# Output products of three mixers evict ahead of the weight splits, with other pooling, order and width of the norm sums

## What was changed

- In `plain`, and in the last product of MLA, VectorE adds the units 3 to 7 to the residual before it splits a further unit; before, units 5 to 7 were taken after a split. The ScalarE order for the last units becomes split, squares, split, squares.
- GpSimd adds seven tiles, not six, for the norms of mla, gla and conv. The att norm keeps six.
- In `sums`, for every norm, `acc2` is multiplied after the last tile of `y` and just ahead of the last tile of squares; it was second.
- For norms over 96-token blocks (ffn2, conv, ffn3) the ones operand has 64 columns instead of 128.
- `gla_o` opens with three units side by side, `conv_out` with two; both had four. The `keep_busy(9)` ahead of `conv_out` goes.

```diff
-        pooled_of = {name: 7 if name.startswith("ffn") else 6 for name in LN}
+        pooled_of = {name: 6 if name == "att" else 7 for name in LN}
...
@@ scalar @@
+            def plain(phase, k, cw):
+                for i in range(3):
+                    hi_next(BASE[phase] + i)
+                for i in range(KD):
+                    if i >= 3:
+                        hi_next(BASE[phase] + i)
+                    squares(k, [i], cw)
...
@@ vector @@
-                        ahead = i >= 5
-                            if ahead:
-                                lo_next(u - back)
...
+            def plain(phase, k, cw):
+                for i in range(3):
+                    lo_next(BASE[phase] + i)
+                for i in range(KD):
+                    u = BASE[phase] + i
+                    dve.wait_ge(unit_done, u + 1)
+                    residual(k, i, u % BANKS, cw)
+                    if i >= 3:
+                        lo_next(u)
...
             for i in range(8):
-                if i >= 5:
-                    lo_next(u + i)
                 dve.wait_ge(unit_done, u + i + 1)
                 dve.wait_ge(part_ready, i + 1)
                 nc.vector.tensor_tensor(y[:, i, TOK], y[:, i, TOK], ps[:, MLA_O_BANK[i % 4], 0:SEQ], ALU.add).then_inc(y_ready, 1)
-                if 3 <= i < 5:
+                if i >= 3:
                     lo_next(u + i)
...
@@ tensor, sums @@
+                n_ones = P // 2 if rows < P else P
...
-                        ins = nc.tensor.matmul(ps[0:rows, bank, base + j * P:base + (j + 1) * P], src[:, at:at + rows], ones[:, :],
+                        ins = nc.tensor.matmul(ps[0:rows, bank, base + j * P:base + j * P + n_ones], src[:, at:at + rows], ones[:, 0:n_ones],
...
+                def pooled_squares():
+                    pe.wait_ge(sums_ready, 2 * k + 2)
+                    column(1, acc2, sum_place(cw)[0] != 6)
+
                 pe.wait_ge(sums_ready, 2 * k + 1)
-                column(0, acc1, True, pooled == KD)
-                pe.wait_ge(sums_ready, 2 * k + 2)
-                ins = column(1, acc2, fresh, pooled == KD)
+                column(0, acc1, True)
                 for n in range(pooled, KD):
                     pe.wait_ge(y_ready, KD * k + n + 1)
                     column(0, y[:, n, :], False, n == KD - 1)
+                    if n == KD - 1:
+                        pooled_squares()
                     pe.wait_ge(sq_ready, KD * k + n + 1)
                     ins = column(1, sq[:, n, :], False, n == KD - 1)
...
-            def wide(phase, cw, k, h_count):
-                opening(phase, cw, h_hi, h_lo, h_split, h_count - KD, 4)
-                for i in range(4, 8):
+            def wide(phase, cw, k, h_count, n_units):
+                opening(phase, cw, h_hi, h_lo, h_split, h_count - KD, n_units)
+                for i in range(n_units, 8):
                     u = BASE[phase] + i
-                    pe.wait_ge(y_ready, KD * k + i - 3)
+                    if i >= 4:
+                        pe.wait_ge(y_ready, KD * k + i - 3)
                     whole(cw, h_hi, h_lo)(u, u % BANKS, i, i // 2, i % BANKS)
-                stats(k, cw, 6)
+                stats(k, cw, 7)
...
-            stats(LN["mla"], TOK, 6)
+            stats(LN["mla"], TOK, 7)
...
-            wide("gla_o", TOK, LN["gla"], H_SPLIT["ffn1"])
+            wide("gla_o", TOK, LN["gla"], H_SPLIT["ffn1"], 3)
...
-            keep_busy(9)
-            wide("conv_out", slice(0, T), LN["conv"], H_SPLIT["ffn3"])
+            wide("conv_out", slice(0, T), LN["conv"], H_SPLIT["ffn3"], 2)
```

More of the change, by code:

```diff
@@ L543, in split_p @@
                     nc.scalar.activation(b_hi[:, n, TOK], p_raw[:, n, :], ACT.Copy).then_inc(p_hi, 1)
-            def plain(phase, k, cw, per=1):
-                early = 3 if per == 1 else 0
-                for i in range(early):
+            def plain(phase, k, cw):
+                for i in range(3):
                     hi_next(BASE[phase] + i)
-                last = dict(PHASES)[phase] - 1
-                for i in range(last + 1):
-                    if early <= i < last or i == last and per > 1:
+                for i in range(KD):
+                    if i >= 3:
                         hi_next(BASE[phase] + i)
[L554 to L557, removed]
+                    squares(k, [i], cw)
             act.dma_start(par[:, :], params).then_inc(in_par, 16)
@@ L1100, in split_p @@
                                             ALU.subtract).then_inc(p_split, 1)
[L1102 to L1105, removed]
+            def plain(phase, k, cw):
+                for i in range(3):
                     lo_next(BASE[phase] + i)
-                for i in range(n_units):
+                for i in range(KD):
                     u = BASE[phase] + i
-                    if i % per == per - 1:
-                        ahead = i >= 5
-                        for back in reversed(range(per)):
-                            if ahead:
-                                lo_next(u - back)
[L1114 to L1119, removed]
+                    dve.wait_ge(unit_done, u + 1)
+                    residual(k, i, u % BANKS, cw)
+                    if i >= 3:
+                        lo_next(u)
             nc.vector.memset(ones[:, :], 1.0).then_inc(zeroed, 1)
@@ L1476, in column @@
                     for j, (at, _) in enumerate(blocks):
-                        ins = nc.tensor.matmul(ps[0:rows, bank, base + j * P:base + (j + 1) * P], src[:, at:at + rows], ones[:, :],
+                        ins = nc.tensor.matmul(ps[0:rows, bank, base + j * P:base + j * P + n_ones], src[:, at:at + rows], ones[:, 0:n_ones],
                                                start=first and j == 0, stop=last, skip_group_check=True)
                     return ins
-                fresh = sum_place(cw)[0] != 6
+                def pooled_squares():
+                    pe.wait_ge(sums_ready, 2 * k + 2)
+                    column(1, acc2, sum_place(cw)[0] != 6)
                 pe.wait_ge(sums_ready, 2 * k + 1)
-                column(0, acc1, True, pooled == KD)
-                pe.wait_ge(sums_ready, 2 * k + 2)
-                ins = column(1, acc2, fresh, pooled == KD)
+                column(0, acc1, True)
                 for n in range(pooled, KD):
```

## The computation

```python
x = layer_norm(DN_ALPHA * x + m, ln1_g[i], ln1_b[i])              # m: MLA or GLA mixer
x = layer_norm(DN_ALPHA * x + conv_ffn(x, ...), ln2_g[i], ln2_b[i])
...
h = layer_norm_2(ALPHA * h + 0.5 * swiglu(h, wg, wu, wd), g, b)
h = layer_norm_2(ALPHA * h + mix, g, b)                           # short_conv or attention
...
mu = jnp.mean(xf, -1, keepdims=True)
var = jnp.mean(jnp.square(xf - mu), -1, keepdims=True)
y = (xf - mu) * lax.rsqrt(var + EPS) * g + b
```

## The kernel as it stood

| | before |
|---|---|
| time of the profiled execution | 1806.16 us |
| its span | 1804.3 us |
| PE busy | 1777.8 us (99%) |
| DVE busy | 1135.4 us (63%) |
| ACT busy | 970.1 us (54%) |
| POOL busy | 116.7 us (6%) |
| granted TensorE clock, mean | 0.997 |
| share of the chain that ended last: PE, DVE, ACT, POOL | 91%, 4%, 2%, 1% |

### One profiled run, no edit

The page is one execution under the profiler, slowest core; times in us unless marked ns, Lnnn a source line. Parts: engine busy times, 40 slices in busy tenths (PEclk is TensorE's granted clock), DMA queues, the critical chain, the costliest instruction groups (busy, mean ns, idle before and its releaser), DMA issues.

```text
span 1804.3 us, 33061 instructions
## 1 busy us (share of the span) xinstructions
PE 1777.8 (99%) x14206; PEld 1742.3 (97%) x14206; DVE 1135.4 (63%) x1835; ACT 970.1 (54%) x1530; POOL 116.7 (6%) x120
## 2 busy tenths in 40 slices
PE   8999999999999999999999999999999999999998
PEld 8999999997899999999999999999999999899998
DVE  6676888565579875655547655554555555765554
ACT  6665766465367664654435455443554444764443
POOL 1001000110020001000011020001100002020002
PEclk9999999999999999999999999999999999999999
DMA  6434455544335555455554535555455554245552
GB/s 214 141 106 152 160 187 186 187 167 151 117 140 200 185 186 185 141 198 173 173 177 146 175 122 190 172 174 176 149 170 170 184 186 160 94 151 188 187 188 94
DMA packets 85041, 297.76 MB, mean 165 GB/s; under 512 B 10496, under 2 KB 13440, under 8 KB 84896
## 3 DMA queue, kind: packets, MB, share of 16 engines
q1 hardware_dynamic: 82400, 294.16, 48.6%
q10 hardware_dynamic: 2496, 1.49, 0.3%
HBM read 294.57 MB, written 1.05 MB: 164 GB/s over the span
## 4 chain that ended last, share of the span: by engine, by line
PE 91%; DVE 4%; ACT 2%; POOL 1%; issue 1%; DMA 1%; ACTq 0%; SPq 0%; DVEq 0%; POOLq 0%
PE ps L1430 29%; PE ps L1432 28%; PE ps L1431 28%; PE ps L1477 1%; POOL acc L853 1%; DVE w_lo L877 1%; DMA raw<-stream 1%; DVE y L913 1%; PE ps L1664 1%; PE ps L1666 1%; ACT w_hi L407 1%; PE ps L1863 0%; DVE y L925 0%; PE ps L1872 0%; ACT a_hi L449 0%
## 5 line engine op out<-in xcount | busy, mean ns | idle before, releaser
L877 DVE TENSOR_TENSOR w_lo<-raw,w_hi 128x1024 fp32r<-128x1024 f32 x557 | 690.8, 1249 | 362.1 <-ACT w_hi L407 236.4
L407 ACT ACTIVATE w_hi<-raw 128x1024 fp32r<-128x1024 f32 x557 | 580.0, 1050 | 182.6 <-DMA raw<-stream 159.3
L1430 PE MATMUL ps<-a_hi,w_hi 128*128 128x256 f32 (+1 forms) x2336 | 668.1, 286 | 8.4 <-DVE a_lo L940 3.6
L1432 PE MATMUL ps<-a_hi,w_lo 128*128 128x256 f32 (+1 forms) x2336 | 663.0, 284 | 0.0
L1431 PE MATMUL ps<-a_lo,w_hi 128*128 128x256 f32 (+1 forms) x2336 | 662.4, 284 | 0.0
L1430 PEld LDWEIGHTS ps<-a_hi,w_hi 128*128 128x128 f32 x2336 | 441.6, 189 | 12.8 <-issue 5.1
L1432 PEld LDWEIGHTS ps<-a_hi,w_lo 128*128 128x128 f32 x2336 | 442.0, 189 | 0.0
L1431 PEld LDWEIGHTS ps<-a_lo,w_hi 128*128 128x128 f32 x2336 | 440.0, 188 | 0.5
L1430 PE MATMUL ps<-h_hi,w_hi 128*128 128x256 f32 (+1 forms) x1376 | 390.9, 284 | 1.4 <-DVE w_lo L877 0.7
L1432 PE MATMUL ps<-h_hi,w_lo 128*128 128x256 f32 (+1 forms) x1376 | 389.3, 283 | 0.0
L1431 PE MATMUL ps<-h_lo,w_hi 128*128 128x256 f32 (+1 forms) x1376 | 388.7, 282 | 0.0
(11 more groups left out here) (230 smaller groups left out, 1479.5 us busy)
## 6 DMA issues: line engine op xcount, KB each, us to landing
raw<-stream SPq DMA_DIRECT2D x557, 512.0 KB, 3.3
x<-xT SPq DMA_DIRECT2D x1, 1024.0 KB, 6.9
out<-x SPq DMA_DIRECT2D x8, 128.0 KB, 1.7
work<-pT ACTq DMA_DIRECT2D x2, 256.0 KB, 2.7
par<-params ACTq DMA_DIRECT2D x1, 283.5 KB, 4.5
tmp<-causal ACTq DMA_DIRECT2D x1, 208.0 KB, 2.5
con<-consts ACTq DMA_DIRECT2D x1, 194.5 KB, 6.4
tmp<-pos ACTq DMA_DIRECT2D x1, 128.0 KB, 15.0
```

The source lines that it names most:

```text
L407: nc.scalar.activation(w_hi[:, u % SLOTS, :], raw[:, u % SLOTS, :], ACT.Copy).then_inc(w_hi_ready, 1)
L877: nc.vector.tensor_tensor(w_lo[:, u % SLOTS, :], raw[:, u % SLOTS, :], w_hi[:, u % SLOTS, :].bitcast(F32), ALU.subtract).then_inc(w_lo_rea ...
L1430: nc.tensor.matmul(dst, wh, xh, start=first, stop=False, skip_group_check=True)
L1432: return nc.tensor.matmul(dst, wl, xh, start=False, stop=last, skip_group_check=True)
```

## Expected

The prediction took TensorE, busy 99% of the span, as the bound. Its terms summed to minus 7.3 us, giving 1799.1; it predicted 1799.2 us, with a range from 1796.5 to 1802.3.

## On the chip

The kernel needs nearly the same time, 0.3% less.

| | before | changed |
|---|---|---|
| median of nine runs each | 1805.77 us (1805.19 to 1807.38) | 1799.45 us (1799.22 to 1803.40) |
| ratio to before, 95% interval | | 0.997 (0.9962 to 0.9978) |
| time of the profiled execution | 1806.16 us | 1802.79 us |
| its span | 1804.3 us | 1800.5 us |
| PE busy | 1777.8 us | 1772.8 us |

The median fell by 6.3 us; the ratio puts it between 4.0 and 6.9 us. The profiled execution is one of the longer ones of the changed kernel: six of the nine took 1799.2 to 1799.6 us, with mean clocks of 0.998 to 1.000.

What follows compares the result with a forecast made beforehand.

Steps and rivals of the forecast that it cites:

- The opening: Ahead of conv_out: with two units TensorE starts at once instead of filling from 1036.19 to 1038.76 us; minus 2.5 us.
- The sums of conv: In conv's norm: 36 records at 0.109 us become 24 at about 0.08, with short waits 2.2 us; minus 1.7 us.
- of ffn2 and ffn3: In these two norms: 24 records go from 2.64 to 1.9 us but for the wait on the last y; minus 0.5 each.
- The mla term: In mla's norm: sums of 2.69 us fall to 16 records of 0.11, GpSimd's seventh tile and last residual late; minus 0.5.
- The gla term: In gla's norm: sums of 2.59 us fall to 16 records of 0.11, GpSimd's seventh tile and last residual late; minus 0.5.
- The att term: In the att norm: TensorE idles 0.95 us for acc2, and twelve records behind it can now go first; minus 1.1 us.
- The four stretches that were to gain nothing: The norms other than conv, ffn2, ffn3, mla, gla and att: claimed to gain nothing.

## Review

### Why the prediction was right in its sum, and where a step was wrong

The forecast was 1799.2 us, and 1799.45 was measured, against 1805.77 before. The main cause is conv_out: the stretch from the reciprocal of ffn2's norm to that of conv's went from 107.25 to 102.92 us, 4.3 us less. A kernel with only the conv part, the narrow ones and the late pooled squares in the norms over 96-token blocks took 1801.24 us, 4.2 below its before. Below, "last product to mean" is the time from the start of a product's last matmul to VectorE's first operation on the sums of the norm behind it.

**The opening (minus 2.5 us): right.** The step said that two units need only splits made long before, and outlast the wait for the last split of `h`. With the opening alone on the kernel before, the last product of conv_in and the first of conv_out were 0.13 us apart, the stretch was 2.66 us shorter, and the kernel took 1803.07 us, 2.9 below its before.

**The sums of conv (minus 1.7) and of ffn2 and ffn3 (minus 0.5 each): right, the latter a little large.** From last product to mean conv took 2.59 us instead of 4.26, and ffn2 and ffn3 2.60 instead of 2.96. The estimate of 0.08 us a record with 96-token blocks was measured as 0.085; with 128 columns put back it was 0.11 and each of the three norms took 0.47 us more. The Trainium skill, "TensorE: Matmul & The Clock Gate", section "LDWEIGHTS (loading the stationary operand)", gives the number of weight columns divided by 1.2 as nanoseconds; that is 80 ns for 96, and the trace agrees within 7%.

The opening also feeds GpSimd sooner. With two units side by side its first add in conv started 7.6 us after the product's first matmul, before it was 12.6 us, and its adds then came at TensorE's pace. Whether the seventh tile would pay in conv with four units side by side no run shows. These are its adds for tiles five to seven of conv in the changed kernel (idle before them, and what ended it, in brackets); the last product matmul started at 1061.00:

```profile
1053.39 1.13 POOL L848 TENSOR_TENSOR acc<-acc,y 128x272 f32<-128x272 f32 x1 [1.14 <-ACT work L422]
1054.49 0.77 POOL L848 TENSOR_TENSOR acc<-acc,work 128x272 f32<-128x272 f32 x1
1056.39 1.14 POOL L848 TENSOR_TENSOR acc<-acc,y 128x272 f32<-128x272 f32 x1 [1.14 <-ACT work L422]
1057.49 0.76 POOL L848 TENSOR_TENSOR acc<-acc,work 128x272 f32<-128x272 f32 x1
1059.39 1.13 POOL L848 TENSOR_TENSOR acc<-acc,y 128x272 f32<-128x272 f32 x1 [1.13 <-ACT work L422]
1060.49 0.77 POOL L848 TENSOR_TENSOR acc<-acc,work 128x272 f32<-128x272 f32 x1
```

It waits for squares each time, so it keeps up.

**The mla term (minus 0.5): right in size.** Last product to mean went from 2.99 to 2.44 us, and GpSimd waits about 1 us for squares in each of its last rounds there too. The fewer records are only part of it: with VectorE's splits and ScalarE's order put back as before, seven tiles kept, it was 2.75. The order also brought something that the prediction had put at nothing: mla's last product matmul started 0.28 us earlier (179.86 against 180.14), and with the old order put back it started at 180.15.

**The gla term (minus 0.5): the step that failed.** The prediction put mla and gla together: of the 0.9 us that eight records fewer save, the late seventh tile of GpSimd and the last residual were to take back about 0.4. In gla the records did fall, but TensorE waited 1.06 and 0.50 us for GpSimd, and last product to mean grew from 3.54 to 4.85 us. GpSimd is the bound there. These are its adds in the changed kernel:

```profile
517.22 0.74 POOL L848 TENSOR_TENSOR acc<-y 128x256 f32<-128x256 f32 x1 [140.28 <-ACT work L422]
...
518.74 1.60 POOL L848 TENSOR_TENSOR acc<-acc,y 128x256 f32<-128x256 f32 x1
520.30 1.72 POOL L848 TENSOR_TENSOR acc<-acc,work 128x256 f32<-128x256 f32 x1
522.10 0.74 POOL L848 TENSOR_TENSOR acc<-acc,y 128x256 f32<-128x256 f32 x1
522.80 0.74 POOL L848 TENSOR_TENSOR acc<-acc,work 128x256 f32<-128x256 f32 x1
...
528.37 0.72 POOL L848 TENSOR_TENSOR acc<-acc,y 128x256 f32<-128x256 f32 x1
529.05 1.70 POOL L848 TENSOR_TENSOR acc<-acc,work 128x256 f32<-128x256 f32 x1
```

Only the first waited: twelve adds back to back from 517.22 to 530.75, 13.5 us, while the product's last matmul started at 527.81. These are two of VectorE's weight splits in the same stretch:

```profile
518.39 1.35 DVE L872 TENSOR_TENSOR w_lo<-raw,w_hi 128x1024 fp32r<-128x1024 f32 x1 [1.10 <-ACT w_hi L407]
522.81 1.81 DVE L872 TENSOR_TENSOR w_lo<-raw,w_hi 128x1024 fp32r<-128x1024 f32 x1
```

An add takes 0.74 us alone. The five adds that started while a split was running took 1.60 to 1.72 us, and each ended 0.6 us after the split did: the add at 518.74 ended at 520.34, the split at 519.74. An add that started first kept its 0.74, and the split was the longer one, 1.81 us for the split at 522.81 beside the add at 522.80. (The Trainium skill, "SBUF — State Buffer", section "Who interferes with whom", says that a VectorE instruction with two SBUF inputs contends with a GpSimd one that reads SBUF; the splits are of that kind, and the trace agrees.) With six tiles for gla in the changed kernel, last product to mean took 3.04 us. The chain of waits of before already showed GpSimd's adds there as the critical piece, 25% of the stretch from 505 to 536 us; the prediction counted the saved records and gave GpSimd's delay too little. With the clock at 1.00 the seventh tile costs 1.6 us (4.60 against 3.04), by one profile of each. All profiles together: 3.54, 3.73 and 4.36 with six tiles and the old order of sums, 3.04 with six and the new one, and 4.60, 4.85 and 5.39 with seven. In the 4.36 TensorE waited for VectorE's last residuals (0.53 and 0.30 us), not for GpSimd. Opening gla's product with three units instead of four brought about 0.1 us: its last matmul started 147.44 us after the reciprocal of the norm before it, in the kernel before 147.57.

**The att term (minus 1.1): mechanism right, size wrong.** Records do run ahead of the pooled squares now. But the pooled `y` is late as well: TensorE waited 0.81 us for it in the changed kernel's profile, and last product to mean went from 4.27 only to 4.15. In three more kernels with the new order of sums it was 3.73 to 3.97, in two with the old order 4.40 and 4.41. So the term is 0.1 us in this pair of profiles and 0.5 us between the means of all with either order. The wait moves: with six tiles in gla it was 0.71 us for VectorE's last residual, and none for GpSimd. And ffn4, whose tile count and width no kernel changed, moved between 2.39 and 3.33 from profile to profile, which bounds how finely this can be told.

**How the sum still came out.** From each norm's reciprocal to the next one's, the two profiles differ by minus 4.3 us (conv), minus 0.7 (ffn2, ffn3), minus 0.8 (mla), minus 0.1 (att) and plus 1.4 (gla). The four stretches that were to gain nothing differ by plus 0.8 together, most of it in ffn0 (0.3) and ffn1 (0.4). That makes minus 3.8 us, the whole difference of the spans; the forecast was minus 7.3, and the median fell by 6.3. The gap between profile and median goes with the clock. In this profile the clock also fell after gla's sums, which it did not in that of before. It ran 3.3 us above its kernel's median (1802.79 against 1799.45), at a mean clock of 0.996, while that of before ran 0.4 above (1806.16 against 1805.77). Six of nine runs of the changed kernel had a mean clock of 0.998 or more and took under 1799.6 us. So the closeness of forecast and median is partly luck. One term had the wrong sign and one was too large, and they were made up for, as far as the mean clocks tell, by runs that met lowered clocks less often than the profiled one. The forecast also set out from a median of three runs, 1806.37 us; from the 1805.77 of nine the same sum gives 1798.5. What sets how often a run meets a lowered clock is open.

### What to carry to other kernels

Ask of each stage whether the helper engine waits for data or runs back to back before giving it one more tile. In mla and conv, where GpSimd waited a microsecond in each of its last rounds, seven tiles came with a gain, together with the other parts of the change; in gla, where GpSimd never waited, the seventh tile cost 1.6 us. In conv, opening with two units side by side instead of four started TensorE earlier, since fewer splits must be ready, and gave GpSimd its first tile 5 us sooner after the product's start. In gla, opening with three instead of four brought next to nothing.

### What the runs showed of the hardware

The granted clock fell in some executions and not in others, in the same code. Behind `gate0`, the product of the gate ahead of gla, at 411 to 415 us, no kernel here differs from before but for what comes earlier; busy times in that stretch, first of the kernel before, then of the changed kernel with 128-column ones (us, PE, PEld, DVE, ACT and POOL busy with counts, granted clock, DMA share, GB/s):

```profile
411.00:413.00 2.00, 1.45 (x6) 1.10 (x7) 1.26 (x2) 1.78 (x4) 0.00 (x0) 0.87 0.37 83
413.00:415.00 2.00, 2.00 (x6) 1.52 (x6) 2.00 (x2) 2.00 (x3) 0.00 (x0) 0.50 0.52 205
```

```profile
411.00:413.00 2.00, 1.84 (x8) 1.53 (x9) 1.59 (x2) 2.00 (x4) 0.00 (x0) 1.00 0.63 215
413.00:415.00 2.00, 2.00 (x11) 1.61 (x10) 2.00 (x3) 1.99 (x3) 0.00 (x0) 1.00 0.12 47
```

From ffn0's reciprocal to the last product matmul of gla it was 147.4 to 147.6 us in the four profiles with the fall, and 145.9 to 146.0 in the three without: about 1.6 us. Just ahead of it, between 408 and 412 us, TensorE's idles are the same in all seven profiles, 0.2, 0.5 and 0.6 us. In gla an idle of 1.06 us and one of 0.50 were followed by a fall, one of 2.01 us in another kernel's profile was too, and one of 2.23 us in a third was not. The Trainium skill, "TensorE: Matmul & The Clock Gate", section "What's actually happening", says that the clock is set by how busy the engine has been recently; the traces agree that idle comes before each of these falls, and show that the idle's length alone doesn't decide it. A difference of 1 to 2 us between single profiles of such a kernel can't be read until the clock's rows of both are laid side by side.
